# First feed-forward up segment: where VectorE makes the low halves of the pieces, and the order at the third tile

### What is the reference?

```python
def modulate(x, g, shift, scale):
    return rms_norm(x, g) * (1 + scale) + shift
def swiglu(h, w1, w2):
    a, b = jnp.split(h @ w1, 2, axis=-1)
    return (jax.nn.silu(a) * b) @ w2
...
    ml = jnp.split((sc @ w_mod[layer] + b_mod[layer])[:, None, :], N_MOD, axis=-1)
    h = h + 0.5 * ml[2] * swiglu(modulate(h, norm_g[layer, 0], ml[0], ml[1]), ffn_w1[layer, 0], ffn_w2[layer, 0])
```

### Which lines change?

VectorE makes the low half of a piece no longer at the end of the piece's own tile, behind the gating, but in the next tile, behind the first of its four modulation products (`between`). At the start of `ffn0.up0` ScalarE does the silu of the first tile before it splits the third tile's weights, which it now does in two halves of 1024 columns, and VectorE gates the first tile before its two halves of the low split. ScalarE's `g_hi` of the first tile follows the split; the other up segments open as before.

```diff
# ScalarE
-                if opens:
+                if segment == "ffn0.up0":
+                    act.wait_ge(pe_done, 1)
+                    nc.scalar.activation(sil[:, 0, :], ps[0][:, 0, :], ACT.Silu).then_inc(sil_ready, 1)
+                    act.wait_ge(w_in[0], 32)
+                    nc.scalar.activation(w_hi[:, 0, 0:1024], w_raw[:, 0, 0:1024], ACT.Copy).then_inc(start_hi, 1)
+                    nc.scalar.activation(w_hi[:, 0, 1024:2048], w_raw[:, 0, 1024:2048], ACT.Copy).then_inc(hi_ready, 1)
+                    act.wait_ge(ps_free[0], 1)
+                    nc.scalar.activation(g_hi[:, 0, :], gated[:, 0, :], ACT.Copy).then_inc(g_hi_ready, 1)
+                    finish(0, 1)
+                elif opens:
...
# VectorE
+            def piece_left(segment, it, slot):
+                if slot:
+                    return piece_at(segment, it, 0)
+                return None if early(it, 1) else piece_at(segment, it - 1, 1)
...
                         def between():
+                            piece_to_low(piece_left(segment, it, slot))
                             if not early(2 * it + slot, 1):
                                 low(2 * it + slot - 1, 1 - slot)
...
                         gating(it, slot)
-                        piece_to_low(piece_at(segment, it, slot))
-                if opens:
+                if segment == "ffn0.up0":
+                    gating(0, 0)
+                    dve.wait_ge(start_hi, 5)
+                    nc.vector.tensor_tensor(w_lo[:, 0, 0:1024], w_raw[:, 0, 0:1024], w_hi[:, 0, 0:1024].bitcast(F32), ALU.subtract)
+                    dve.wait_ge(hi_ready, 3)
+                    nc.vector.tensor_tensor(w_lo[:, 0, 1024:2048], w_raw[:, 0, 1024:2048], w_hi[:, 0, 1024:2048].bitcast(F32),
+                                            ALU.subtract).then_inc(lo_ready, 1)
+                    low(0, 0)
+                    gating(0, 1)
+                elif opens:
...
```

More of the change, by code:

```diff
@@ L776, in up @@
                     finish(0, 1)
+                if opens:
                     if segment in ("ffn0.up0", "ffn1.up0"):
```

### What did one profiled run look like?

The page is one execution under the profiler, slowest core; times in us unless marked ns, Lnnn a source line. Parts: engine busy times, 40 slices in busy tenths (PEclk is TensorE's granted clock), DMA queues, the critical chain, the costliest instruction groups (busy, mean ns, idle before and its releaser), DMA issues.

```text
span 1783.5 us, 25786 instructions
## 1 busy us (share of the span) xinstructions
PE 1749.9 (98%) x9970; PEld 1498.7 (84%) x9970; DVE 1192.1 (67%) x1912; ACT 711.3 (40%) x1067; POOL 92.6 (5%) x65
## 2 busy tenths in 40 slices
PE   8999999999999999999999999999999999999998
PEld 6777887888897788888888888888888898689998
DVE  5688878878999557776676377766333534865554
ACT  5433246556566334221222342222223433754443
POOL 0000000031221020000000200000002000010001
PEclk9999999999999999999999999999999999999999
DMA  8686568552333234544553345454223342035553
GB/s 344 238 316 264 181 248 329 189 173 108 131 140 121 71 109 175 194 159 167 212 197 110 115 163 191 147 186 162 94 68 121 130 178 71 2 142 183 193 181 127
DMA packets 52632, 295.56 MB, mean 166 GB/s; under 512 B 5936, under 2 KB 7216, under 8 KB 28496
## 3 DMA queue, kind: packets, MB, share of 16 engines
q1 hardware_dynamic: 52560, 294.61, 45.8%
HBM read 274.66 MB, written 19.92 MB: 165 GB/s over the span
## 4 chain that ended last, share of the span: by engine, by line
PE 83%; DVE 8%; ACT 3%; DMA 3%; issue 2%; SPq 0%; POOL 0%; DVEq 0%; ACTq 0%; POOLq 0%
PE ps_all L2093 25%; PE ps_all L2097 25%; PE ps_all L2094 25%; DVE mod_junk L1261 3%; DVE w_lo L1241 2%; DMA start_w<-in_w_start 1%; DMA mod_raw<-in_w_mod 1%; PE ps_all L2089 1%; PE banks L2415 1%; PE banks L2670 1%; PE banks L2454 1%; ACT normed L718 1%; PE banks L2490 1%; DVE gated L1293 1%; DVE sq L1250 0%
## 5 line engine op out<-in xcount | busy, mean ns | idle before, releaser
L2093 PE MATMUL ps_all<-a_hi,w_lo 128*128 128x512 f32 (+1 forms) x1832 | 649.9, 355 | 6.0 <-DVE w_lo L1241 2.3
L2097 PE MATMUL ps_all<-a_lo,w_hi 128*128 128x512 f32 (+1 forms) x1832 | 646.5, 353 | 2.1 <-DVE a_lo L1425 1.2
L2094 PE MATMUL ps_all<-a_hi,w_hi 128*128 128x512 f32 (+1 forms) x1832 | 645.1, 352 | 0.0
L1241 DVE TENSOR_TENSOR w_lo<-w_raw,w_hi 128x2048 fp32r<-128x2048 f32 (+5 forms) x172 | 315.9, 1837 | 135.1 <-ACT w_hi L708 134.8
L2093 PEld LDWEIGHTS ps_all<-a_hi,w_lo 128*128 128x128 f32 x1832 | 345.3, 188 | 58.4 <-DVE w_lo L1241 8.0
L2097 PEld LDWEIGHTS ps_all<-a_lo,w_hi 128*128 128x128 f32 x1832 | 345.8, 189 | 51.2 <-DVE a_lo L1425 2.6
L2094 PEld LDWEIGHTS ps_all<-a_hi,w_hi 128*128 128x128 f32 x1832 | 345.4, 189 | 46.8 <-issue 0.5
L708 ACT ACTIVATE w_hi<-w_raw 128x2048 fp32r<-128x2048 f32 (+5 forms) x172 | 265.5, 1544 | 255.2 <-PE ps_all L2097 253.9
L1261 DVE SCALAR_TENSOR_TENSOR mod_junk<-mod_raw,cond 128x1024 bf16<-128x1024 f32 x256 | 302.7, 1220 | 13.6 <-DMA mod_raw<-in_w_mod 7.9
L2093 PE MATMUL ps_all<-g_hi,w_lo 128*128 128x512 f32 (+1 forms) x734 | 261.3, 356 | 1.3 <-DVE w_lo L1241 1.3
L2094 PE MATMUL ps_all<-g_hi,w_hi 128*128 128x512 f32 (+1 forms) x734 | 259.4, 353 | 0.0
(11 more groups left out here) (297 smaller groups left out, 1599.9 us busy)
## 6 DMA issues: line engine op xcount, KB each, us to landing
w_raw<-in_tiles SPq DMA_DIRECT2D x112, 1024.0 KB, 4.8
mod_raw<-in_w_mod SPq DMA_DIRECT2D x64, 1024.0 KB, 4.8
w_raw<-in_tiles SPq DMA_DIRECT2D x32, 768.0 KB, 4.1
w_raw<-in_tiles SPq DMA_DIRECT2D x32, 640.0 KB, 3.8
start_w<-in_w_start SPq DMA_DIRECT2D x8, 1024.0 KB, 18.7
scaled<-in_split SPq DMA_DIRECT2D x12, 512.0 KB, 4.7
parts<-normed SPq DMA_DIRECT2D x12, 512.0 KB, 2.7
parts<-sq SPq DMA_DIRECT2D x12, 512.0 KB, 3.0
```

Of the source, the lines that this page charges most:

```text
L1241: nc.vector.tensor_tensor(w_lo[:, slot, b:size], w_raw[:, slot, b:size], w_hi[:, slot, b:size].bitcast(F32), ALU.subtract).then_inc(lo_rea ...
L2093: pe.matmul(dst, w[1], x[0], start=start, stop=False)
L2094: pe.matmul(dst, w[0], x[0], start=False, stop=False)
L2097: return pe.matmul(dst, w[0], x[1], start=False, stop=stop_)
```

### What were the times without the change?

| what | value |
|---|---|
| time, median of 3 runs | 1792.14 us (1785.22 to 1794.26) |
| profiled execution, its own time | 1785.65 us |
| its span | 1783.5 us |
| TensorE (PE) busy | 1749.9 us, 98% |
| VectorE (DVE) busy | 1192.1 us, 67% |
| ScalarE (ACT) busy | 711.3 us, 40% |
| VectorE modulation product, line 1261 | x256, mean 1220 ns |
| chain that ended last | PE 83%, DVE 8%, ACT 3%, DMA 3% |
| bytes moved over the span | 295.56 MB, mean 166 GB/s |

### Did it help?

The kernel now needs 0.78% more time.

The changed kernel takes 1804.99 us, median of 5 runs (1801.92 to 1806.79), against 1791.4 us for the kernel before measured beside it (1785.22 to 1794.26). The ratio is 1.0078, with a 95% interval of 1.0059 to 1.0096: about 14 us slower.

The account below looks back on a forecast made before the run. VectorE was taken to set the first up segment's pace; some 1.5 us from its shorter round and 1.0 us at the opening gave 2.5 to 3 us off 1792.14, so 1789 us, range 1781 to 1794.

Parts of the forecast that it names:

- the loop: First up segment: rows requested after the low half's store, low half behind a product needing them; 11.4 us against 11.47.
- about 1 us of issuing (my estimate): Loop's term for SyncE's issuing, added to 8.0 us landing, 1.22 product and 1.23 low half.
- The shorter round of VectorE: First up segment: a product fills VectorE's idle time, round about 10.25 us; up to 0.59 us in some seven tiles, 4 us.
- a third of that: Share of the 4 us counted on because the second loop takes part: some 1.5 us.
- The strongest way to the other side: Rows land later still: loop 12 us a tile, seven tiles lose 0.5 us each, about 1795 us with the opening's gain.
- four pieces in the second up segment: The only exception to the claim that nothing changes elsewhere; no size given.
- VectorE did set the pace of the kernel before: First up segment before: VectorE sets the 11.47 us tile, idle 1.85 us each waiting for ScalarE's high half.
- The opening: Start of first up segment: TensorE's 1.0 us wait for the first gating goes, 1.0 us gained.
- 10.88 us: TensorE's time for a tile in the first up segment when nothing holds it.

### Why was the prediction wrong?

The prediction said 1789 us, 1781 to 1794, most likely within 0.5% of the kernel before. Measured were 1804.99 us against 1791.4, 0.78% slower.

**Main cause.** The change closed a loop through SyncE's order of requests. The next tile's `w_mod` rows are asked for only after the store of the piece's low half, and the change made that low half wait for a product on such rows. In the changed kernel one round measures 1.22 us for the low half, 2.25 us until the rows are asked for, 7.8 us until they are in, and 1.15 us for the product, 12.4 us; the mean of six is 12.78 us, where TensorE's tile had taken 11.36 us. VectorE's wait for rows rose from 4.6 to 30.9 us between 38 and 200 us. With the rows asked for ahead of the low half's store in both up segments, nothing else moved, that wait fell to 7.4 us and the tile to 11.26 us (the kernel then took 1794.96 us, since its second up segment lost 4 us of its own); with this in the first up segment and the second put back as before, the kernel took 1786.45 us against 1788.39, a ratio of 0.9993 (0.9979 to 1.0007).

**The step that failed.** The prediction saw the loop and put it at 11.4 us, hardly under the 11.47 of a tile before, adding 8.0 us of landing, 1.22 for the product and 1.23 for the low half to "about 1 us of issuing (my estimate)". That term was mis-sized: three other DMAs are issued ahead of the rows, and the time from the end of the low half to their request is 2.25 us; before it was already 1.9 us (140.54 to 142.44), which SyncE's timeline would have shown. With 2.25 in place of 1 the sum is 12.7 us, against the 12.78 measured. The second fault is in the total. The shorter round of VectorE was to bring 4 us, and the prediction kept a third of that in spite of the loop. VectorE's round and the loop do not share a gain: the longer of the two sets the pace, and a loop of 11.4 us against a pace of 11.36 to 11.47 leaves next to nothing to count.

**The strongest way to the other side** was the right loop by the wrong term: rows that land later still, a loop of 12 us in seven tiles, 1795 us. The rows landed 8.4 us after their issue in the median of 95 to 160 us, against 8.0 before; what was missing was the issuing. The loop ran at 12.78 us, and after the seven tiles the kernel was 9.3 us behind. It acted also where the prediction saw only "four pieces in the second up segment": VectorE waited 10.6 us for rows from 200 to 380 us, against 2.3 before, and 3.4 us more were lost in that segment. Another 1.5 us went between the two segments, where TensorE waits 1.75 us for its low weights (0.26 before); what made these late was not followed. The sum, 14.2 us, covers the 13.6 us between the medians.

**What held.** VectorE did set the pace of the kernel before, through its wait for the high half of the piece: asking for the rows earlier in that kernel left the tile at 11.39 us and the wait at 14.4 us, and in the trace of before the chain followed back from 150 to 100 us passes through ScalarE's high half in every tile. The opening gave what was expected: TensorE's 1.0 us wait for the first gating is gone, and the third silu comes at 65.22 us, 1.0 us earlier than with the opening put back (66.20). With the opening put back and the pieces' new place kept, the kernel took 1805.4 us against 1789.16, so the opening has no part in the loss.

**The 4 us that VectorE's shorter round promised** are not there either once the rows come in time: the tile takes 11.21 to 11.26 us, not 10.88, because ScalarE then waits up to 1.2 us a tile for the weights, which land last: with the rows first in the first segment alone, the chain followed back from 165 to 100 us runs through the weights' transfers for 42.3% of that stretch, and from a request for weights behind one low half's store (106.58) to the one two tiles later (129.10) it is 22.5 us, 11.26 a tile. With the weights asked for first as well, the load of the next piece came last, ScalarE waited 22.6 us for it, the tile took 13.64 us and the kernel 1803.86. Whether some order of these five DMAs brings 10.88 us is open.

The Trainium skill, "DMA: Bandwidth & Descriptors", section "Rules for kernel authors", advises to issue a DMA early and wait for it late; the traces agree, since 30.9 us of waiting fell to 7.4 with the request alone moved ahead. The same page of the Trainium skill, section "Anatomy of one DMA", gives about 2.0 us plus bytes over 436 GB/s for one DMA issued by GpSimd. For the 3 MB of the four DMAs from the low half's store to the rows, taken as one transfer, that makes an estimate of 9.2 us; here SyncE issues them, and from the first issue at 124.56 to the product at 134.43 it took 9.9 us.

### What carries over to other kernels?

An engine whose work gates a DMA issue is part of a loop: follow it once around, from the end of that work through every request that the issuing engine puts ahead, the landing, and the work that needs the data, and compare the whole with the present pace. Before a task is moved behind a wait for data, look whether the request for that data stands behind the task; if so, move the request too. And the rounds of two loops do not add or share: the longer one is the pace (here 12.78 us against 11.36), so filling an idle time pays only as far as the next loop.

### What did the runs show of the hardware that was not expected?

With the rows asked for first, the DMA engines were busy 93.5% between 95 and 160 us and moved 329 GB/s in the mean, although single slices of that stretch reached 449 GB/s. The kernel before moved 324 GB/s in the same stretch at 85.7%, and with only the rows' request moved ahead in it 322 GB/s at 91.5%, at the same pace. So here, where stores to HBM alternate with loads, a higher busy share meant hardly a higher rate; by which part of the traffic it rose was not looked into.

In the changed kernel the granted TensorE clock fell for a few microseconds. Busy time of the engines by stretch, ending with granted clock, DMA share and GB/s:

```profile
98.00:100.00 2.00, 1.76 (x8) 1.13 (x6) 2.00 (x3) 0.20 (x1) 0.00 (x0) 1.00 0.08 33
100.00:104.00 4.00, 2.33 (x6) 1.85 (x7) 4.00 (x6) 0.40 (x1) 0.00 (x0) 0.73 1.03 348
104.00:108.00 4.00, 4.00 (x17) 3.22 (x16) 1.81 (x4) 1.80 (x3) 0.00 (x0) 0.84 0.97 406
108.00:112.00 4.00, 4.00 (x19) 3.31 (x18) 2.88 (x4) 1.59 (x1) 0.00 (x0) 1.00 0.36 147
```

TensorE had stood idle for 1.7 us of the second stretch, waiting for its low weights, and from 102 to 105 us the granted clock was 0.50, the lower of its two levels, 1.2 GHz. A wait of the same length, 1.69 us before 127.25, was followed by no such fall (1.00 from 125 to 130 us). The tile with the fall took 14.68 us between silus (99.80 to 114.48). The next took 11.12 us, and VectorE's rounds (gatings at 105.39 and 118.10, 12.7 us apart) did not lengthen, so it cost no time here.
